# Log-gate sums of the prefix steps as products of two fp32r parts, and rows of x held one tile at a time

**Trace summary.** The page is one execution under the profiler, slowest core; times in us unless marked ns, Lnnn a source line. Parts: engine busy times, 40 slices in busy tenths (PEclk is TensorE's granted clock), DMA queues, the critical chain, the costliest instruction groups (busy, mean ns, idle before and its releaser), DMA issues. The chain is left out here.

```text
span 1293.8 us, 48344 instructions; the slowest of 8 cores (1279.3 to 1293.8 us)
## 1 busy us (share of the span) xinstructions
PE 1145.2 (89%) x21906; PEld 1020.5 (79%) x21906; DVE 615.2 (48%) x1343; ACT 465.5 (36%) x994; POOL 285.0 (22%) x305
## 2 busy tenths in 40 slices
PE   4899999999999999999999999699977574598867
PEld 3789888989999999999999999588866563467644
DVE  3766576555345252543535321144228625547444
ACT  3634543553333334333343320242144320515522
POOL 0244144324122240412304100010105302110211
PEclk8899999999999999999999999799967556599879
DMA  7613211211202112021120215273000002664531
GB/s 201 141 37 84 84 50 39 84 36 35 83 19 67 52 35 84 3 83 49 38 68 19 80 34 144 58 229 113 5 6 3 7 4 70 209 206 130 176 108 67
DMA packets 77142, 98.30 MB, mean 76 GB/s; under 512 B 13243, under 2 KB 64889, under 8 KB 76802
## 3 DMA queue, kind: packets, MB, share of 16 engines
q1 hardware_dynamic: 73068, 89.82, 23.7%
q0 software_dynamic: 2560, 5.02, 1.1%
q10 hardware_dynamic: 1310, 0.37, 0.1%
HBM read 80.28 MB, written 15.48 MB: 74 GB/s over the span
## 5 line engine op out<-in xcount | busy, mean ns | idle before, releaser
L1703 PE MATMUL p_pj<-p_x_high,p_w_high 128*128 128x256 f32 x672 | 202.8, 302 | 19.2 <-DVE p_w_low L2112 19.2
L1703 PE MATMUL p_pj<-p_w_high,p_x_high 128*128 128x256 f32 (+1 forms) x672 | 207.9, 309 | 2.5 <-DVE p_w_low L2112 2.4
L1703 PE MATMUL p_pj<-p_w_low,p_x_high 128*128 128x256 f32 (+1 forms) x672 | 191.4, 285 | 0.0
L1703 PE MATMUL p_pj<-p_w_high,p_x_low 128*128 128x256 f32 (+1 forms) x672 | 191.0, 284 | 0.3 <-issue 0.3
L1703 PE MATMUL p_pj<-p_x_high,p_w_low 128*128 128x256 f32 x672 | 190.8, 284 | 0.0
L1703 PE MATMUL p_pj<-p_x_low,p_w_high 128*128 128x256 f32 x672 | 190.7, 284 | 0.0
L1703 PEld LDWEIGHTS p_pj<-p_x_high,p_w_high 128*128 128x128 f32 x672 | 128.9, 192 | 22.3 <-issue 19.4
L1703 PEld LDWEIGHTS p_pj<-p_w_high,p_x_high 128*128 128x128 f32 x672 | 128.1, 191 | 9.1 <-DVE p_w_low L2112 1.9
L1703 PEld LDWEIGHTS p_pj<-p_x_low,p_w_high 128*128 128x128 f32 x672 | 129.1, 192 | 0.6
L1703 PEld LDWEIGHTS p_pj<-p_w_low,p_x_high 128*128 128x128 f32 x672 | 128.2, 191 | 0.8 <-issue 0.2
L1703 PEld LDWEIGHTS p_pj<-p_x_high,p_w_low 128*128 128x128 f32 x672 | 128.8, 192 | 0.0
(11 more groups left out here) (666 smaller groups left out, 2388.4 us busy)
## 6 DMA issues: line engine op xcount, KB each, us to landing
p_x_raw<-in_x_fm SPq DMA_DIRECT2D x32, 512.0 KB, 6.0
p_x_rows<-in_x_rows SPq DMA_DIRECT2D x16, 1024.0 KB
work<-in_w_in SPq DMA_DIRECT2D x6, 1024.0 KB, 10.7
work<-in_w_in SPq DMA_DIRECT2D x12, 512.0 KB, 6.9
att_rows<-p_rows SPq DMA_DIRECT2D x20, 256.0 KB, 2.5
wo<-in_w_out SPq DMA_DIRECT2D x6, 512.0 KB, 6.9
c_kT<-att_rows SPq DMA_DIRECT2D x10, 256.0 KB, 5.2
p_rows<-in_w_in SPq DMA_DIRECT2D x8, 256.0 KB, 7.2
```

The source lines that it names most:

```text
L1703: last = mm(out, lhs[a], rhs[b], start=start and n == 0, stop=stop and n == 2)
```

**Timings so far.**

| | before |
|---|---|
| median time | 1295.28 us |
| profiled execution: its time, its span | 1295.56 us, 1293.8 us |
| spans of the 8 cores | 1279.3 to 1293.8 us |
| TensorE (PE) busy in the span | 1145.2 us, 89% |
| VectorE (DVE) busy | 615.2 us, 48% |
| ScalarE (ACT) busy | 465.5 us, 36% |
| GpSimd (POOL) busy | 285.0 us, 22% |

**Computes.**

```python
h = x * rsqrt(mean(x * x) + eps) * norm_w
p = h @ w_in                     # columns of all mixers
f = lb + (1 - lb) * sigmoid(p_f) # HGRN2: forget gate; log_f = log(f), kh = (1 - lb) * sigmoid(-p_f)
# per chunk: gcum = cumsum(log_f), g_last = gcum at the chunk's end
S = S * exp(g_last) + (kh * exp(g_last - gcum)).T @ v
```

**Change tried.** In each of the 14 prefix steps the log gates `ls` are split on VectorE into fp32r parts, high (a copy) and low (the difference). The suffix sums, three fp32 products of 256 columns, become six fp32r ones; the totals, four fp32 products of one column, become eight fp32r ones of two. The suffix sums stand one slot later, in the slot of the totals. The tile of rows of x becomes one of 128 rows: tile 1 of a step is fetched when tile 0 has been squared, and squared five slots later (in steps 0 and 1 it lies in another buffer). The constants of the convolution that were not read are dropped.

```diff
-    ahead = {3: [("norm", 0)], 7: [("split", 0)], 9: [("split", 1)], 12: [("split", 2), ("diag", 0)],
+    ahead = {3: [("norm", 0)], 7: [("split", 0)], 8: [("norm", 1)], 9: [("split", 1)], 12: [("split", 2), ("diag", 0)],
...
-                    for n, name in ((1, "gates"), (2 if wide else 3, "ls"), (3 if wide else 4, "suffix"),
+                    for n, name in ((1, "gates"), (2 if wide else 3, "ls"), (4 if wide else 5, "suffix"),
                                     (4 if wide else 5, "total")):
...
-        ones, eps = sb("ones", [P, P]), sb("eps", [P, 1])
-        x_rows = sb("x_rows", [P, TILES, DM])
+        ones_r, suffix_r = sb("ones", [P, P], F32R), sb("suffix", [P, P], F32R)
+        ones, eps = ones_r[:, :].bitcast(F32), sb("eps", [P, 1])
+        ls_parts = [sb(f"ls_{n}", [P, TILES, BW], F32R) for n in ("high", "low")]
+        x_rows = sb("x_rows", [P, DM])
...
+        def rows_of_x(s, t):
+
+            return x_rows[:, :] if t == 0 or s > 1 else rows[:, :, :].rearrange("p a n -> p (a n)")
...
-                if name == "norm" and 0 < s < SAMPLE_STEP:
-                    fetch_rows(s + 1)
+                if name == "norm" and k == 0 and 1 < s < SAMPLE_STEP:
+                    fetch_rows(s, 1)
+                if name == "norm" and k == 1 and 0 < s < SAMPLE_STEP:
+                    fetch_rows(s + 1, 0)
...
-                need(pe, "ls_ready", s)
+                need(pe, "ls_parts", s)
...
-                mm(out[:, BW:], suffix, ls[:, 1, 0:BW], start=True, stop=True)
-                mm(out[:, 0:BW], suffix, ls[:, 0, 0:BW], start=True, stop=False)
-                done(mm(out[:, 0:BW], ones[:, :], ls[:, 1, 0:BW], start=False, stop=True), "suffix_ps")
+                for n, part in enumerate((high, low)):
+                    mm(out[:, BW:], suffix_r[:, :], part[:, 1, :], start=(n == 0), stop=(n == 1))
+                for n, part in enumerate((high, low)):
+                    mm(out[:, 0:BW], suffix_r[:, :], part[:, 0, :], start=(n == 0), stop=False)
+                for n, part in enumerate((high, low)):
+                    last = mm(out[:, 0:BW], ones_r[:, :], part[:, 1, :], start=False, stop=(n == 1))
+                done(last, "suffix_ps")
...
-                        last = mm(bank_of["total", s][:, pair:pair + 1], ls[:, t, pair * P:(pair + 1) * P], ones[:, 0:1],
-                                  start=(t == 0), stop=(t == TILES - 1))
+                        for n, part in enumerate(ls_parts):
+                            last = mm(bank_of["total", s][:, 2 * pair:2 * pair + 2], part[:, t, pair * P:(pair + 1) * P],
+                                      ones_r[:, 0:2], start=(t == 0 and n == 0), stop=(t == TILES - 1 and n == 1))
...
-            def norm(s):
-                need(act, "rows_in", s, 16 * STRIPS if s == SAMPLE_STEP else 16)
+            def norm(s, half):
+                tiles = -(-tokens_in(s) // P)
...
-                for t in range(tiles):
-                    done(do(x_rows[:, t, :], x_rows[:, t, :], ACT.Square, accum_out=rstd[:, scales_of(s), t:t + 1]),
-                         "sq_sum")
+                if half < tiles:
+                    need(act, f"rows_in{half}", s, 16 * STRIPS if s == SAMPLE_STEP else 16)
+                    of = rows_of_x(s, half)
+                    done(do(of, of, ACT.Square, accum_out=rstd[:, scales_of(s), half:half + 1]), "sq_sum")
+                if half == 0:
+                    return
...
                 done(stt(ls[:, :, :], z[:, :, :], 0.0, lab[:, :, :], ALU.min, SUB), "ls_ready")
                 need(dve, "ls_ready", s)
+                free(dve, "total_ps", s)
+                high, low = (part[:, :, :] for part in ls_parts)
+                done(V.tensor_copy(high, ls[:, :, 0:BW]), "ls_parts")
+                need(dve, "ls_parts", s, 1)
+                done(tt(low, ls[:, :, 0:BW], high, SUB), "ls_parts")
```

More of the change, by code:

```diff
@@ L1309, in prefix_order @@
     FINAL_SLOT = next(n for n, entries in enumerate(slots) if "zfin" in entries)
-    ahead = {3: [("norm", 0)], 7: [("split", 0)], 9: [("split", 1)], 12: [("split", 2), ("diag", 0)],
+    ahead = {3: [("norm", 0)], 7: [("split", 0)], 8: [("norm", 1)], 9: [("split", 1)], 12: [("split", 2), ("diag", 0)],
              14: [("rstd_row", 0)], 16: [("split", 3)]}
     if m == 0:
-        ahead = {13: [("norm", 0), ("split", 0)], 14: [("split", 1)], 15: [("split", 2), ("diag", 0)],
+        ahead = {13: [("norm", 0), ("norm", 1), ("split", 0)], 14: [("split", 1)], 15: [("split", 2), ("diag", 0)],
                  17: [("split", 3), ("rstd_row", 0)]}
@@ L1323, in prefix_order @@
                  (("split", 0, 2 * half), ("split", 0, 2 * half + 1), ("weights", 0, half))]
-        return first + [("norm", 0, 0), ("diag", 0, 0)]
+        return first + [("norm", 0, 0), ("norm", 0, 1), ("diag", 0, 0)]
     units = []
@@ L1400, in prefix_states @@
         ident, masks = sb("ident", [P, P]), sb("masks", [P, C_W])
-        convw = sb("convw", [P, 6, CONV])
+        convw = sb("convw", [P, 4, CONV])
         ealog, dtb = sb("ealog", [P, H]), sb("dtb", [P, H])
-        ones, eps = sb("ones", [P, P]), sb("eps", [P, 1])
-        x_rows = sb("x_rows", [P, TILES, DM])
+        ones_r, suffix_r = sb("ones", [P, P], F32R), sb("suffix", [P, P], F32R)
+        ones, eps = ones_r[:, :].bitcast(F32), sb("eps", [P, 1])
+        ls_parts = [sb(f"ls_{n}", [P, TILES, BW], F32R) for n in ("high", "low")]
+        x_rows = sb("x_rows", [P, DM])
         x_raw = sb("x_raw", [P, KD, TOKENS])
@@ L1461, in prefix_states @@
         S = {n: (semaphore(n), per) for n, per in (
-            ("rows_in", 16), ("x_in0", 16), ("x_in1", 16), ("sq_sum", 2), ("lnx", 1), ("rstd_ready", 1),
+            ("rows_in0", 16), ("rows_in1", 16), ("x_in0", 16), ("x_in1", 16), ("sq_sum", 2), ("lnx", 1), ("rstd_ready", 1),
             ("diag_ready", 2), ("row_ps", 1), ("row_ready", 1), ("high_ready", 4), ("low_ready", 4),
@@ L1465, in prefix_states @@
             ("a_in", 1), ("vC_ready", 2), ("halo_ready", 1), ("conv_k", 8), ("conv_v", 7),
-            ("tanh_ready", 2), ("kvc_ready", 2), ("lab_steps", 3), ("ls_ready", 1), ("gates_ready", 2),
+            ("tanh_ready", 2), ("kvc_ready", 2), ("lab_steps", 3), ("ls_ready", 1), ("ls_parts", 2), ("gates_ready", 2),
             ("kx_ready", 1), ("kg_ready", 1), ("eglC_ready", 1), ("dsc_ps", 1), ("SC_ready", 2),
@@ L1477, in prefix_states @@
         loads, setup, w_in = semaphore("loads"), semaphore("setup"), [semaphore(f"w_in{n}") for n in range(len(PRE_GROUPS))]
-        masks_in, w_late = semaphore("masks_in"), semaphore("w_late")
+        masks_in, suffix_in, w_late = semaphore("masks_in"), semaphore("suffix_in"), semaphore("w_late")
         w_high, w_low, att_out = semaphore("w_high"), semaphore("w_low"), [semaphore(f"att_out{n}") for n in (0, 1)]
@@ L1574, in _ @@
                              (normw[:, :], io["norm_w_fm"]),
-                             (convw[:, :, :], io["conv_w_fm"]),
+                             (convw[:, :, :], io["conv_w_fm"][:, 2:, :]),
                              (ealog[:, :], io["delta_a_log"].broadcast_to([P, H])),
@@ L1578, in _, with fetch_rows @@
                 sp.dma_start(dst, src).then_inc(loads, 16)
-            def fetch_rows(s):
-                free(sp, "sq_sum", s)
-                src = io["x_rows"][s * TOKENS:s * TOKENS + tokens_in(s), :]
+            def fetch_rows(s, t):
+                at = s * TOKENS + t * P
                 if s == SAMPLE_STEP:
+                    free(sp, "sq_sum", s)
                     for j in range(STRIPS):
-                        sp.dma_start(x_rows[strip_rows(j, EXTRA), 0, :], src).then_inc(S["rows_in"][0], 16)
-                else:
-                    sp.dma_start(x_rows[:, :, :], src.rearrange("(t p) n -> p t n", p=P)).then_inc(S["rows_in"][0], 16)
+                        sp.dma_start(x_rows[strip_rows(j, EXTRA), :], io["x_rows"][at:at + EXTRA, :])\
+                            .then_inc(S["rows_in0"][0], 16)
+                    return
+                if s or t and s > 1:
+                    sp.wait_ge(S["sq_sum"][0], TILES * s + (t if s > 1 else 0))
+                sp.dma_start(rows_of_x(s, t), io["x_rows"][at:at + P, :]).then_inc(S[f"rows_in{t}"][0], 16)
             def fetch_channels(s, half):
@@ L1629, in _ @@
                 fetch_weights(half)
-            fetch_rows(0)
+            for t in range(TILES):
+                fetch_rows(0, t)
             fetch_weights(2)
@@ L1634, in _ @@
                 fetch_channels(1, half)
-            fetch_rows(1)
+            for t in range(TILES):
+                fetch_rows(1, t)
             sp.dma_start(masks[:, :], io["consts"][:, at:at + C_W]).then_inc(masks_in, 16)
@@ L1747, in suffix_sums @@
             def suffix_sums(s):
-                need(pe, "ls_ready", s)
+                need(pe, "ls_parts", s)
                 if s == 0:
                     pe.wait_ge(masks_in, 16)
+                    pe.wait_ge(suffix_in, 1)
```

(42 more changed lines are left out.)

**Estimate beforehand.** TensorE was taken to bound the prefix stage. From 1295.3 us, 7 us off for fp32r products, 1 us back for late solve levels and 2 us for banks gave 4 us net: 1291.0 us, range 1286.5 to 1295.5.

**After the run.** Run time went up by 1.2%.

The changed kernel takes 1310.98 us (median of 4 runs, 1305.95 to 1312.98) against 1295.36 us before (4 runs by now, 1294.74 to 1299.27): a ratio of 1.0118, 95% interval 1.0085 to 1.015. It is slower by about 15.6 us, where 1291.0 us was forecast, in a range up to 1295.5 us. Single runs in which cores of one die show a lower granted clock than the rest and take longer, as happens with any kernel here, are set aside.

A forecast was written before the change was run, and what follows sets the result against it.

The forecast's parts named there:

- TensorE bounds the prefix stage: Prefix stage: TensorE, busy 98.70 of 100 us, sets the time, so work leaving its list there shortens the end.
- The saving of the fp32r products: Suffix sums in 14 prefix steps: six fp32r products take 0.71 us instead of 1.22 us, saving 0.5 us a step, 7 us.
- VectorE's copy and subtraction: Prefix steps: a copy and a subtraction a step, some 0.68 us each, 19 us in all, on a half-free VectorE.
- the 1 us allowed: Prefix stage: 1 us added for levels of the solve that come late through VectorE's added work.
- the one on banks in the early steps: Six early steps: totals take the finished projection's bank and wait for its two reads, about 0.4 us with the hand-over.
- the strongest way to a slower time: All 14 steps: in-order VectorE reads the suffix bank late, TensorE waits 0.8 us each, giving 1299 us; slower overall: chance 0.12.
- the 0.1 us forecast for those: Eight later steps: the next projection waits for the suffix sums' 0.69 us read, mostly behind the totals: 0.1 us.
- rows of x one tile at a time cost nothing: Prefix steps: fetching rows one tile at a time lies five slots ahead of need and costs nothing.

**Why the prediction was wrong.**

The main cause: the suffix sums were moved into the slot of the totals, and in the six early steps both then use one PSUM bank back to back, since a projection holds the other. TensorE sits idle until VectorE has read the suffix sums, 2.0 us in five of these steps and 1.1 us in the first (11.1 us in all). Behind such a wait its granted clock drops to 0.50 for some 3.4 us, 1.7 us of work a time. With that one move made in the kernel before, it took 1310.88 us against 1295.29 us; with the whole change but the totals in PSUM columns of their own, it took 1291.0 us.

- That TensorE bounds the prefix stage was right: it is busy over 97% there before, and its new waits came out in the time.
- The saving of the fp32r products was put at 0.5 us a step, 7 us in all. It measured 0.33 us a step in the later steps (54.66 against 55.0 us on the slowest cores; 0.27 us by the medians of the eight cores). Over 14 steps that would be 4.6 us, an estimate. The fp32r products do start every 0.12 us, but the six with what follows take 0.98 us and not 0.71: the first one takes 0.23 us to the next start, and 0.28 us pass from the last one to the totals. The direction was right, the size 50% too big. In the early steps the waits hide this term; with the totals in columns of their own an early step took 43.5 us against 44.0 to 44.4 us, and no run separates what of that is the products and what the columns.
- VectorE's copy and subtraction were priced 0.68 us each; the copy took 0.43 us, the subtraction 0.69 us. The kernel with the totals in columns of their own had both and was 4.3 us faster than before, about the gain of the products, so this work cost nothing to speak of, less than the 1 us allowed.
- The step that failed is the one on banks in the early steps. It said that the totals would take the bank of the projection just finished and wait 0.4 us for its two reads. The slot was miscounted. An early step deals 64 pieces of projection work over 20 slots. The projection `F1`, from which the slots of the log gates are counted, ends with piece 48, in slot 14, so suffix sums and totals both fall into slot 19, where the projection `I` is still under way. Its bank is shut to both, and the totals must take the one that the suffix sums have just filled. The wait is therefore for VectorE's read of the sums, 2.0 us, five times the price put on it.
- The reason why that read is late was named, as the strongest way to a slower time: VectorE works in order and has other work before it. But it was put at 0.8 us in all 14 steps, with 1299 us. It is 2.0 us in five steps, 1.1 us in one and none in the eight later ones, where no projection is under way in that slot; the 0.1 us forecast for those didn't come either.
- The clock wasn't in the sum at all. Filling the idle 2 us with 16 products that change nothing kept the granted clock at 1.00 and took 8.4 us off the time from step 0 to step 6 (7.5 us by the medians of the eight cores). So about 8 us of the loss came not from waiting, but from what TensorE did slower afterwards. The Trainium skill, page "TensorE: Matmul & The Clock Gate", section "A second HAM failure mode: psum-queue depth-cycling", tells of another kernel, in which short idle times between groups of products, with PSUM banks cycled, made the clock swing between its two levels and cost throughput. This case's trace agrees, with 2.0 us of waiting and 1.7 us of slowed work a time: such a wait costs more than its length.
- That rows of x one tile at a time cost nothing was right: alone they gave a ratio of 0.9998, interval 0.998 to 1.0016.

The account: 11.1 us of waits and 8.4 us of clock, less the estimated 4.6 us from the products, is 14.9 us; 15.6 us were measured. The kernel with the totals apart took exactly the forecast 1291.0 us; that is chance, as it is another kernel and the terms of the sum were other ones.

**What to carry to other kernels.**

Before two small products are put side by side on an engine that bounds the stage, write down for every kind of step which bank each gets and what has to be read first, with the rest of the reader's list before that read, not only the read's own length. Don't price an idle gap of TensorE in a fully busy stretch by its length alone: here gaps of 2.0 us cost 3.7 us each. Compare the granted clock of the stretch first when a kernel slows with equal busy time. When two small products have to stand side by side, columns of another bank that are free at that time are a cheap place for the smaller result: here that turned 1311 us into 1291 us.

**What the runs showed of the hardware that was not expected.**

The clock doesn't fall behind every idle gap, and length alone doesn't decide it. Counted on all eight cores between 98 and 300 us, it fell behind 34 of the 40 gaps of 2.0 us in the changed kernel, and behind 27 of the 40 gaps of 1.4 us with only the move made in the kernel before. The kernel before has gaps too, of 0.9 to 1.2 us in five of the early steps, ahead of products of the triangular solve, on every core, and the clock never fell behind one of these. But in the kernel with the totals in columns of their own it fell once behind a gap of only 0.80 us, at a product of the state chain:

```profile
106.57 0.39 PE L1913 MATMUL p_maps<-p_SB,work 64*64 64x64 f32 x6 [0.80 <-issue]
```

```profile
105.00:106.00 1.00, 0.77 (x7) 1.00 0.77 276
106.00:107.00 1.00, 0.43 (x7) 1.00 0.14 51
107.00:108.00 1.00, 1.00 (x9) 1.00 0.13 41
108.00:109.00 1.00, 1.00 (x7) 0.54 0.00 0
...
111.00:112.00 1.00, 1.00 (x42) 0.76 0.94 180
```

That step took 46.5 us where its neighbours took 43.5 us. With the rows of x held one tile at a time in the kernel before, the same product came late on three of the eight cores, once each, behind gaps of 0.91, 1.16 and 2.56 us, with "issue" as its reason, and the clock fell there as well (behind the gap of 1.16 us it stood at 0.50 from 243 to 245 us). The kernel before has one such gap too, of 1.25 us on one core, and there the clock stayed at 1.00. What these gaps waited for no run here shows. The drop can come with a lag: at the gap of 0.80 us above the clock falls about 1.5 us after TensorE is busy again, and behind the wait of 2.00 us in the early step it falls 0.7 us after, so in a timeline the slow products stand well behind their cause.
